# RWKV time mix on one core: VectorE's bonus product, weight pieces and a value mix placed behind the Gram takes, GpSimd's output products placed in the inverse stretch

### Which function is being tuned?

```python
z = z + (prev - z) * mu                        # token shift: the "mix" of r, k, v
r, k, v, wd, ad, gd = split_cols(z, RWKV_SPLIT)
...
y = wkv7_scan(r_h, heads(decay), k_h, v_h, -kk, kk * a_h)
...                                            # normalised over each head
y = y * ln_w + ln_b
bonus = sum(r_h * k_h * r_k, axis=-1, keepdims=True) * v_h
y = y + bonus.reshape(B, S, RWKV_DIM)
return y * g
```

### Which lines change?

The gates and bonus terms get memory of their own. In each quarter, VectorE computes the bonus product after the Gram takes (with a semaphore for TensorE), splits the next quarter's first weight piece together with its second one near the end of the inverse, and mixes the second half of v after "low" is taken. GpSimd's output products for q-1 move behind its masks of "low"; TensorE's output transposes and ScalarE's copies of them move behind the inverse. The loads of the attention stage wait for the last output instead of the last gates.

```diff
-        g_q, t3_q = (b_h.rearrange("p n t -> p (n t)"), k_h.rearrange("p n t -> p (n t)"))
-        g_q, t3_q = (x.rearrange("p (c x) -> p c x", c=TT) for x in (g_q, t3_q))
+        g_q, t3_q = (view(at + 2564 + 1024 * n, TT, 256) for n in range(2))
 # order of jobs (PSUM banks), and TensorE
             job(q, "v", 0)
-            if q:
-                twice(q - 1, "out")
             job(q, "v", 1)
...
                 job(q, "my", g, 1)
+            if q:
+                twice(q - 1, "out")
 # sync engine
-                    sp.wait_ge(sem("gates_ready"), 4)
+                    sp.wait_ge(sem("rwkv_o_ready"), 4)
                     load("nsa", L_NSA)
 # TensorE
                 fill(J[q, "v", 0], some_channels(J[q, "v", 0], w_v, range(3, KT)))
-                if q:
-                    rwkv_out(q - 1)
                 to_channels(J[q, "v", 1], h_both)
...
+                pe.wait_ge(sem("bonus_ready"), q + 1)
                 by_head(J[q, "bonus"], t1_q)
...
                     pair_of_tiles(J[q, "my", g, 1], g, inv, mid)
+                if q:
+                    rwkv_out(q - 1)
 # ScalarE (mix_of of v, 1 now streams no piece ahead)
                 mix_of(q, "v", 0)
-                stream_to(J[q, "v", 1])
-                if q:
-                    rwkv_out(q - 1)
                 mix_of(q, "v", 1)
...
                     to_pair(J[q, "mu", g, 1], g, mid)
+                if q:
+                    rwkv_out(q - 1)
 # GpSimd
             for q in range(4):
-                if q:
-                    scale_output(q - 1)
...
                         pool.tensor_tensor(part(e_m[m], g), part(low, g), over(m_e[:, m, :], 8), ALU.mult).then_inc(
                             sem("between_ready"), 1)
+                if q:
+                    scale_output(q - 1)
 # VectorE
-                if q:
-                    dve.wait_ge(sem("rwkv_o_ready"), q)
                 tt(b_h, av_q, pi_q, ALU.mult)
...
-                for n in range(2):
-                    stt(t1_q[:, n, :], r_q[:, n, :], params("r_k", 2 * q + n), k_q[:, n, :], ALU.mult, ALU.mult)
                 mix_of(q, "v", 0)
-                stream_to(J[q, "v", 1])
-                mix_of(q, "v", 1)
                 for x in range(2):
                     ...  # take of "low"
+                mix_of(q, "v", 1)
...  # Gram takes and the first turned powers
+                for n in range(2):
+                    ins = stt(t1_q[:, n, :], r_q[:, n, :], params("r_k", 2 * q + n), k_q[:, n, :], ALU.mult, ALU.mult)
+                ins.then_inc(sem("bonus_ready"), 1)
                 for g in range(2):
                     turn_power(g, 0)
...
                     sum_into(J[q, "pd", g, 2], g, invt)
-                stream_to(next_k)
...
                     sum_into(J[q, "my", g, 1], g, invt)
+                stream_to(next_k)
```

More of the change, by code:

```diff
@@ L255, in build_program @@
         ln_q = view(at + 2052, 2, 256)
-        assert at + 2564 <= ARENA
+        assert at + 4612 <= ARENA
         v_mid, y_q = (view(1024 * n, TT, 256, of=extra) for n in range(2))
@@ L1713, in _, with to_mix @@
             mixes = [0]
-            def to_mix(j, rest):
+            def to_mix(j, rest, ahead=1):
                 m = mixes[0]
@@ L1720, in to_mix @@
                     act.wait_ge(sem("mixed"), m - 1)
-                stream_to(j)
+                stream_to(j, ahead)
                 wait_full(act, j)
@@ L1762, in mix_of @@
                 k = {"r": 0, "k": 8, "v": 16}[kind] + 2 * q + n
-                to_mix(J[q, kind, n], mu_rest[:, k:k + 1])
+                to_mix(J[q, kind, n], mu_rest[:, k:k + 1], ahead=0 if (kind, n) == ("v", 1) else 1)
             act.wait_ge(x_out, 16)
@@ L2400, in _, with mix @@
             mixes = [0]
-            def mix(j, o, mu):
+            def mix(j, o, mu, ahead=1):
                 m = mixes[0]
                 mixes[0] += 1
-                stream_to(j)
+                stream_to(j, ahead)
                 wait_read(dve, j)
@@ L2432, in mix_of @@
                     dve.wait_ge(x_out, 16)
-                mix(J[q, kind, n], o[:, n, :], params("mu_rkv", k + 2 * q + n))
+                mix(J[q, kind, n], o[:, n, :], params("mu_rkv", k + 2 * q + n), 0 if (kind, n) == ("v", 1) else 1)
             def sum_into(j, g, t):
```

### Where does the old version spend its time?

How to read it: one execution, slowest core, us unless ns; L and a number is a source line. 1 busy time by engine, 2 the same in 40 slices (tenths; PEclk the granted TensorE clock), 3 DMA queues, 4 the chain that set the end, 5 groups by cost and what they waited for, 6 DMA issues and landing times.

```text
span 1558.7 us, 31420 instructions
## 1 busy us (share of the span) xinstructions
PE 1508.0 (97%) x13402; PEld 1240.6 (80%) x13402; DVE 901.0 (58%) x1667; ACT 690.8 (44%) x1260; POOL 119.9 (8%) x78
## 2 busy tenths in 40 slices
PE   7999999999999999999999999999999999999998
PEld 5787867778779787888786777888887888888887
DVE  3658455648485674842256996442346777777223
ACT  5543265573352634424235998422235333434122
POOL 0004000002232222421000000000000000000000
PEclk9999989999999999999999999999999999999999
DMA  6322212431020110217121000223332232323231
GB/s 225 108 83 82 82 55 95 156 100 52 17 73 11 55 37 29 56 24 163 55 82 55 2 2 15 96 94 108 106 138 82 94 108 81 109 85 104 89 115 68
DMA packets 110971, 124.27 MB, mean 80 GB/s; under 512 B 21321, under 2 KB 94665, under 8 KB 110449
## 3 DMA queue, kind: packets, MB, share of 16 engines
q1 hardware_dynamic: 107904, 114.85, 23.3%
q10 hardware_dynamic: 2928, 7.41, 1.4%
HBM read 118.04 MB, written 4.21 MB: 78 GB/s over the span
## 4 chain that ended last, share of the span: by engine, by line
PE 81%; DVE 11%; ACT 5%; issue 2%; SPq 1%; DMA 1%; POOL 0%; DVEq 0%; ACTq 0%; POOLq 0%
PE bank L807 77%; PE bank L817 3%; DVE arena L2084 3%; ACT arena L1476 3%; DVE arena L2087 3%; DVE weights_lo L2084 1%; ACT L1476 1%; ACT weights_hi L1476 1%; DVE arena L2259 1%; DVE arena L2091 1%; DMA arena<-in_c_rwkv 1%; DVE extra L2084 0%; DVE arena L2451 0%; SPq L792 0%; DVE arena L2177 0%
## 5 line engine op out<-in xcount | busy, mean ns | idle before, releaser
L1476 ACT ACTIVATE arena<-bank 128x512 f32<-128x512 f32 (+2 forms) x407 | 220.4, 569 | 537.5 <-PE bank L807 486.5
L2084 DVE TENSOR_TENSOR weights_lo<-weights,weights_hi 128x1024 fp32r<-128x1024 f32 (+1 forms) x190 | 239.8, 1262 | 304.1 <-ACT weights_hi L1476 297.4
L807 PE MATMUL bank<-h_hi,weights_hi 128*128 128x512 f32 (+1 forms) x1008 | 401.0, 398 | 3.7 <-DVE weights_lo L2084 1.5
L807 PE MATMUL bank<-h_hi,weights_lo 128*128 128x512 f32 (+1 forms) x1008 | 393.9, 391 | 0.0
L807 PE MATMUL bank<-h_lo,weights_hi 128*128 128x512 f32 (+1 forms) x1008 | 393.8, 391 | 0.0
L807 PE MATMUL bank<-arena 64*64 64x64 f32 (+6 forms) x6978 | 321.1, 249 | 20.0 <-DVE arena L2087 5.9
L807 PEld LDWEIGHTS bank<-arena 64*64 64x64 f32 (+3 forms) x6978 | 257.0, 141 | 75.4 <-issue 57.1
L1476 ACT ACTIVATE weights_hi<-weights 128x1024 fp32r<-128x1024 f32 (+1 forms) x190 | 200.2, 1054 | 173.7 <-PE bank L807 170.9
L807 PEld LDWEIGHTS bank<-h_hi,weights_hi 128*128 128x128 f32 (+1 forms) x1008 | 189.8, 188 | 50.3 <-issue 6.2
L807 PEld LDWEIGHTS bank<-h_hi,weights_lo 128*128 128x128 f32 (+1 forms) x1008 | 189.7, 188 | 40.5
L807 PEld LDWEIGHTS bank<-h_lo,weights_hi 128*128 128x128 f32 (+1 forms) x1008 | 190.1, 189 | 37.5
(11 more groups left out here) (174 smaller groups left out, 1648.7 us busy)
## 6 DMA issues: line engine op xcount, KB each, us to landing
weights<-in_w_in SPq DMA_DIRECT2D x39, 1024.0 KB, 5.3
weights<-in_ffn_up SPq DMA_DIRECT2D x22, 1024.0 KB, 5.1
weights<-in_ffn_down SPq DMA_DIRECT2D x10, 1024.0 KB, 5.0
weights<-in_w_out SPq DMA_DIRECT2D x8, 1024.0 KB, 5.0
weights<-in_w_in SPq DMA_DIRECT2D x16, 256.0 KB, 4.5
weights<-in_w_branch_rwkv SPq DMA_DIRECT2D x4, 1024.0 KB, 5.0
weights<-in_w_branch_nsa SPq DMA_DIRECT2D x4, 1024.0 KB, 5.1
weights<-in_w_in SPq DMA_DIRECT2D x5, 512.0 KB, 3.7
```

The costliest lines, as they stand in the source:

```text
L807: return pe.matmul(o, w, x, start=first, stop=last)
L1476: return act.activation(o, i, f, **kw)
L2084: return dve.tensor_tensor(o, a, b, op)
```

### How fast was the old version?

| what | value |
|---|---|
| median of 3 runs | 1559.76 us (1557.4 to 1564.76) |
| profiled execution | 1560.56 us, span 1558.7 us |
| TensorE (PE) busy | 1508.0 us, 97% |
| VectorE (DVE) busy | 901.0 us, 58% |
| ScalarE (ACT) busy | 690.8 us, 44% |
| GpSimd (POOL) busy | 119.9 us, 8% |
| mean granted TensorE clock | 0.987 of full |

### What was expected?

TensorE's idle time around the Gram takes bounded the gain at about 2.4 us a quarter, 9.6 over four. About 1.0 us in the first quarter plus 0.5 in each of three gave 2.5 us: 1557.3 us, range 1550.5 to 1563.0.

### What happened to the run time?

The kernel now needs 0.51% more time.

| | before | after |
|---|---|---|
| median | 1559.66 us, 6 runs (1557.4 to 1564.76) | 1568.39 us, 6 runs (1566.62 to 1570.98) |
| ratio after to before | | 1.0051, 95% interval 1.0031 to 1.0071 |
| span of the profiled execution | 1558.7 us | 1565.5 us |
| mean granted TensorE clock in it | 0.987 | 0.985 |
| time mix, from GpSimd's last fill ahead of it to the start of its last output product | 311.00 to 702.18: 391.2 us | 309.30 to 710.50: 401.2 us |

The change made the kernel slower.

What follows compares the result with a forecast made beforehand.

Steps and rivals of the forecast that it cites:

- VectorE is the chain before the powers: Around the Gram takes, from 535 to 558 us, the chain of waits was said to run almost wholly through VectorE.
- up to 4.8 us leave it: VectorE's path per quarter gets up to 4.8 us shorter: bonus product 1.4, one weight piece 1.23, another 2.15 us saved.
- the powers are ready about 1.9 us earlier: Turned powers, which TensorE waits for after the Gram takes, were estimated ready about 1.9 us earlier.
- The weight piece beside GpSimd: In quarters two to four, VectorE's weight piece beside GpSimd's output product falls from 3.38 to 1.23 us, saving 2.15.
- forecast to give 1.0 us: The first quarter of the RWKV stage was to become about 1.0 us shorter.
- A quarter can give at most 2.4 us: TensorE's idle times around the Gram takes, 0.22, 0.80 and 1.39 us, limit a quarter's gain to about 2.4 us.
- about 0.5 us net remains: Each of the last three quarters was to gain about 0.5 us; new waiting was put at 0.1 to 1.3 us.
- The sum itself: Gains over the four quarters: about 1.0 us in the first and 0.5 in each of three, 2.5 us in all.
- The strongest way to slower: Next-stage loads wait for GpSimd's last output product; weights slip from 708.9 to about 718 us; 5 us TensorE wait gives 1562.
- GpSimd's moved products may hold up the centring of v: In the RWKV quarters, GpSimd's moved output products might delay the centring of v; no size was given.

### Why was the prediction wrong?

The kernel became 0.51% slower (1568.39 against 1559.66 us) where 1557.3 us, slightly faster, was forecast; the time also lies above the forecast range, which ended at 1563.0. **The main cause is TensorE's clock.** With the change TensorE waits 1.74 us ahead of the first powers behind the Gram products, and again 0.3 to 1.2 us soon after (in the second quarter the first stop came earlier and showed no releaser). In three quarters of four the granted clock fell behind these waits from 1.00 to 0.50, against one of four before. Counting each microsecond at half clock as half a microsecond lost, the clock cost 15.4 us of the time mix instead of 5.1 us, 10.3 us more, and the time mix became 10.0 us longer.

The strongest evidence is a run that puts work into the gap. With VectorE's bonus product back at its old place, the changed kernel took 1567.8 us, with the gap and its clock cost of 15.4 us as they were. With TensorE's bonus product, work that is done anyway, moved into the gap as well, it took 1557.6 us, and the clock cost 6.8 us. The counts of quarters come from one trace of each kernel, but the timed runs agree: the six of the changed kernel had a clock of 0.983 to 0.987, and 46 runs of the kernel before had 0.989 on average. The seven of these 46 with a clock of 0.983 to 0.985 took 1567.6 us on average, about as long as the changed kernel.

Point by point:

- *VectorE is the chain before the powers, up to 4.8 us leave it, and the powers are ready about 1.9 us earlier.* The weight piece beside GpSimd did fall from 3.38 to 1.23 us. But part of what was moved had been hidden: VectorE now idles about 3 us before "low" is there. In the first quarter, forecast to give 1.0 us, all of it had been hidden: the first powers came 58.7 us after the start of the time mix instead of 58.0.
- *A quarter can give at most 2.4 us, and about 0.5 us net remains.* The bound left out a wait of 0.37 us before the second power, and was too high for the first quarter, whose waits came to 1.5 us in all. Leaving the clock out, the time mix went from 386.1 to 385.8 us: about nothing instead of 2.5 us. The price of the value mix, which now stands between "low" and the Gram takes with 0.74 us, was left out, and the bonus product took 2.39 us beside GpSimd's adds instead of 1.4. These are small errors.
- *The sum itself.* This is the step that failed. It counted TensorE's idle time as so many microseconds to win or to lose, took the speed of its work as given, and so put the clock at nothing; the clock cost 10.3 us more. How much TensorE waited does not tell it: from "low" to its bonus product the waits of the first quarter grew from 1.5 to 2.5 us, those of the third shrank from 2.6 to 2.1 us, and the clock fell in both. In each quarter that was hit, some 7 to 10 us of the time behind ran at half clock. The trace of before had a hint: in its second quarter TensorE stopped 2.15 us in the Gram products, and its clock fell behind that.
- *The strongest way to slower, the later loads of the next stage.* The loads came 17 us later, about half of it because the time mix ended later, and TensorE did not wait for them.
- *GpSimd's moved products may hold up the centring of v.* They did, 2.54 instead of 1.22 us in the third quarter, but the moved output products alone gave 1560.5 us, 0.9978 of the kernel before beside it. They are not the cause.

What of the change does harm: the bonus product moved alone made 1568.9 us of the kernel before (5.1 us by the clock, 4.6 us by the new wait), and the value mix and weight pieces with the output products, without the bonus product, made 1567.8 us. Either of the two is enough to bring the clock down, and they do not add up.

Left open is the rule by which the clock falls. The length of one gap does not decide it: with the bonus product moved alone, the clock fell in the first quarter behind waits of 1.08, 0.37 and 1.16 us, while waits of 0.80, 1.39 and 0.37 us in the third quarter of the kernel before left it at 1.00. Nor does a stop of a given length: in the second quarter one of 2.15 us in the kernel before was followed by a fall, and one of 2.13 us and a wait of 1.11 us in the changed kernel were not. The kernel with the gap used still lost some clock in its first two quarters, in the first behind a wait of only 0.37 us. So the gaps make a fall more frequent; no run here fixes when it comes. Nor is the cause known of the stops that the trace marks as "issue".

### What carries over to other kernels?

Where TensorE is nearly always busy, look at how its idle time is laid out and not only at how much there is: read the granted clock of the microseconds behind each gap. When an engine that feeds TensorE is relieved, put work that TensorE has to do anyway into the gap that opens, before anything else is moved. And before work is taken off the chain of another engine, see when the input that this engine needs next is ready: if that is no earlier, the work had been hidden, and the engine will only wait. Here VectorE then idled 3.08 us for "low".

### What did the runs show of the hardware?

- The clock of TensorE goes with most of the spread of this kernel's times. Over 46 runs of the kernel before, 1555.4 to 1568.6 us, the correlation with the mean granted clock is -0.94, and 0.001 of clock goes with 1.2 us.
- The clock fell to half behind short waits: for about 10 us in the first quarter of the changed kernel, where none was longer than 1.74 us, and also with the bonus product moved alone, where none of that quarter was longer than 1.16 us. In 1.5 us at half clock TensorE was at 34 small products instead of 60.
